# Expert stage of a hybrid backbone: packed gathers and copies at register addresses

**Profiler page.** One profiled execution on the slowest core, in us unless ns is written; L12 is line 12 of the kernel. 1 busy time (PEld: TensorE's weight loads), 2 busy tenths in 40 slices (PEclk: granted clock), 3 DMA queues, 4 the chain that ended last, 5 costly groups with the idle time before them and its releaser, 6 DMA issues. The chain is left out here.

```text
span 2184.8 us, 30834 instructions
## 1 busy us (share of the span) xinstructions
PE 1905.4 (87%) x12586; PEld 1103.6 (51%) x12586; DVE 617.1 (28%) x1531; ACT 364.0 (17%) x749; POOL 125.5 (6%) x200
## 2 busy tenths in 40 slices
PE   6998777987999999999689986778889999999994
PEld 3555555655454544544345555566545454454442
DVE  3034567452101111010122436754510101101012
ACT  1111333121110101010021123331311010101101
POOL 0002022200000000000000112112000000000000
PEclk8999889997999999999899998999889999999997
DMA  8551000034998898989576310001389889898982
GB/s 320 213 199 47 15 1 2 30 141 180 400 379 349 354 376 355 376 346 379 219 283 231 135 49 1 1 16 35 120 344 387 354 354 376 353 377 344 375 355 97
DMA packets 43729, 506.35 MB, mean 232 GB/s; under 512 B 5104, under 2 KB 7152, under 8 KB 8688
## 3 DMA queue, kind: packets, MB, share of 16 engines
q1 hardware_dynamic: 41472, 502.98, 57.1%
q10 hardware_dynamic: 2160, 2.03, 0.3%
HBM read 502.90 MB, written 2.10 MB: 231 GB/s over the span
## 5 line engine op out<-in xcount | busy, mean ns | idle before, releaser
L1583 PE MATMUL bank<-arena 128*64 128x512 f32 x2048 | 447.1, 594 | 0.0
L1583 PEld LDWEIGHTS bank<-arena 128*64 128x64 f32 x2048 | 141.3, 136 | 281.4 <-issue 277.5
L1598 PE MATMUL bank<-arena 128*64 128x512 f32 x1024 | 226.8, 594 | 22.5 <-ACT arena L1694 20.8
L478 PE MATMUL bank<-arena 128*128 128x385 f32 x704 | 242.6, 502 | 4.2 <-ACT arena L914 4.2
L1561 PE MATMUL bank<-arena 128*128 128x128 f32 x1536 | 190.6, 282 | 45.3 <-DVE arena L1678 23.8
L1561 PEld LDWEIGHTS bank<-arena 128*128 128x128 f32 x1536 | 179.1, 194 | 78.6 <-DVE arena L1678 50.2
L478 PEld LDWEIGHTS bank<-arena 128*128 128x128 f32 x704 | 135.4, 196 | 96.7 <-issue 12.1
L1590 PE MATMUL bank<-arena 128*128 128x384 f32 (+2 forms) x768 | 174.9, 384 | 1.8 <-DVE arena L1678 1.8
L875 POOL TENSOR_TENSOR arena<-arena,const 128x256 f32<-128x256 f32 x168 | 123.4, 759 | 699.0 <-DVE arena L1219 565.3
L1590 PEld LDWEIGHTS bank<-arena 128*128 128x128 f32 x768 | 123.3, 190 | 59.8 <-issue 27.8
L1598 PEld LDWEIGHTS bank<-arena 128*64 128x64 f32 x1024 | 71.8, 135 | 155.6 <-issue 128.8
(11 more groups left out here) (250 smaller groups left out, 1805.1 us busy)
## 6 DMA issues: line engine op xcount, KB each, us to landing
arena<-in_exp_w SPq DMA_DIRECT2D x198, 2048.0 KB, 12.3
arena<-in_w_mod SPq DMA_DIRECT2D x48, 1024.0 KB, 5.8
arena<-in_w_in SPq DMA_DIRECT2D x22, 1024.0 KB, 8.3
arena<-in_w_out SPq DMA_DIRECT2D x8, 768.0 KB, 4.2
const<-in_const SPq DMA_DIRECT2D x1, 2213.5 KB, 10.9
arena<-in_w_rest SPq DMA_DIRECT2D x2, 1024.0 KB, 4.8
x_sb<-in_xT SPq DMA_DIRECT2D x1, 1536.0 KB, 6.2
out_yT<-arena SPq DMA_DIRECT2D x1, 1536.0 KB, 5.1
```

The lines of the kernel that those rows point to most:

```text
L478: last = mm(b[:, 0:W - 2], w[:, c, j * P:(j + 1) * P], hT[:, c, 1:W - 1], start=(c == 0), stop=(c == KC - 1))
L1583: last = mm(b[HALF[j], :], Xg[:, c, j, :], unit[2 * m + j][:, c * DE:(c + 1) * DE], start=(c == 0), stop=(c == KC - 1))
L1598: last = mm(b[HALF[j], :], hidT[:, f_, j, :], unit[4 + j][:, lo:lo + 512], start=(f_ == 0), stop=(f_ == FC - 1))
```

**Timings so far.**

| | before |
|---|---|
| median of 3 runs | 2186.44 us |
| profiled execution | 2184.8 us span, one execution |
| PE busy | 1905.4 us, 87% |
| PEld busy | 1103.6 us, 51% |
| DVE busy | 617.1 us, 28% |
| ACT busy | 364.0 us, 17% |
| HBM read | 502.90 MB |

**Task.**

```python
def grouped_expert_mlp(xf, e_idx, e_w, w1, w3, w2):
    ...
    flat_e = e_idx.reshape(-1)
    order = jnp.argsort(flat_e)
    ...
    xb = x_pad[slot_tok].reshape(n_blocks, MOE_BLOCK, d)

    def expert_block(args):
        x_blk, e = args
        hid = jax.nn.silu(x_blk @ w1[e]) * (x_blk @ w3[e])
        return hid @ w2[e]

    yb = lax.map(expert_block, (xb, block_exp)).reshape(n_slots, d)
    y = jnp.zeros((n_tok + 1, d), xf.dtype).at[slot_tok].add(yb * slot_w[:, None])
    return y[:n_tok]
```

**Modification.** The assignments of all experts are numbered through, expert after expert (`places`: a prefix sum over the counts gives each expert its offset). Six gathers a layer, of 128 consecutive assignments each, fill a packed buffer `Xs`; the first is done before the first pair, the others in pairs 0 to 4, each in both halves. For each pair ScalarE and VectorE load the two offsets into registers and copy two ranges of 64 columns from `Xs` to `Xg`. The first six pairs are unrolled; the others are a loop and a last pair. In the pairs that gather, both halves now come ahead of the down projections.

```diff
+GATHERS = 2 * T // P
...
                 def pairs(eng, body):
 
-                    with eng.Fori(0, LAST) as i:
-                        body(i, False)
-                    body(LAST, True)
+                    for i in range(GATHERS):
+                        body(i)
+                    with eng.Fori(GATHERS, LAST) as i:
+                        body(i)
+                    body(LAST)
+
+                def gathers(i):
+
+                    return isinstance(i, int) and i < GATHERS - 1
+
+                def last(i):
+                    return isinstance(i, int) and i == LAST
 
...
+                        pe.wait_ge(sem("window_low"), i + 1)
+                        if isinstance(i, int) and i == 0:
+                            pe.wait_ge(sem("a_emptied"), 1)
+                        else:
+                            emptied_a(pe, i - 1, "down")
...
+                        emptied_b(pe, i, "up")
                         for f_ in range(FC):
-                            last = nc.tensor.transpose(bB[:, f_ * P:(f_ + 1) * P], hid[:, f_ * P:(f_ + 1) * P], ident)
-                        last.then_inc(sem("b_filled"), 1)
-                        emptied_a(pe, i, A_WT)
-                        if not last_pair:
-                            pe.wait_ge(sem("sel_ready"), i + 2)
+                            end = nc.tensor.transpose(bB[:, f_ * P:(f_ + 1) * P], hid[:, f_ * P:(f_ + 1) * P], ident)
+                        end.then_inc(sem("b_filled"), 1)
+                        emptied_a(pe, i, "wt")
+                        if gathers(i):
+                            pe.wait_ge(sem("picks_ready"), i + 2)
                             gather(0)
+                        emptied_b(pe, i, "ht")
+                        if gathers(i):
+                            gather(1)
+                            emptied_a(pe, i, "tokens")
                         for j in range(2):
                             loaded(i, 2, j)
-                        emptied_b(pe, i, B_HT)
-                        if not last_pair:
-                            emptied_a(pe, i, A_TOK)
-                        down(i, 0, last_pair)
-                        down(i, 1, last_pair)
-                        if not last_pair:
-                            emptied_b(pe, i, B_DOWN)
-                            gather(1)
-
-                    pe.wait_ge(sem("sel_ready"), 1)
+                        down(0)
+                        if gathers(i):
+                            emptied_b(pe, i, "tokens")
+                        down(1)
+
+                    def body(i):
+                        up(i)
+                        if not (isinstance(i, int) and i == 0):
+                            scatter()
+                        rest(i)
+
+                    pe.wait_ge(sem("picks_ready"), 1)
                     gather(0)
                     gather(1)
-                    up(0)
-                    rest(0, False)
-                    with pe.Fori(1, LAST) as i:
-                        up(i)
-                        scatter()
-                        rest(i, False)
-                    up(LAST)
-                    scatter()
-                    rest(LAST, True)
-                    emptied_a(pe, LAST, A_DOWN - 1)
-                    emptied_b(pe, LAST, B_DOWN)
+                    pairs(pe, body)
+                    emptied_a(pe, LAST, "down")
+                    emptied_b(pe, LAST, "down")
                     scatter()
 
                 @block.vector
                 def _(dve):
                     v = nc.vector
-
-                    def select(i):
-
-                        pair = bass.ds(i * 2, 2)
-                        iota = ck("iota", SLOTS)[:, None, :].to_broadcast([P, 2, SLOTS])
+                    L = Lane(dve, "round_steps")
+                    tt, ts, stt = v.tensor_tensor, v.tensor_scalar, v.scalar_tensor_tensor
+
+                    def places():
+
+
+
+                        L.step(ts(kept, count[:, :], 0.0, float(SLOTS), ALU.max, ALU.min), hold=False)
+                        L.step(ts(inside, pos3, 0.0, float(SLOTS - 1), ALU.max, ALU.min))
+                        L.step(v.tensor_tensor_scan(first, ck("ones", N_EXP), kept, 0.0, ALU.mult, ALU.add), hold=False)
+                        L.step(tt(inside, inside, pos3, ALU.is_equal))
+                        L.step(tt(offs, first, kept, ALU.subtract))
+                        L.sig(v.tensor_copy(offs_i[:, :], offs), "offsets_ready", hold=False)
+                        L.step(tt(rank, pos3, offs[:, None, :].to_broadcast([P, TILES, N_EXP]), ALU.add))
+                        L.step(stt(rank, rank, 1.0, inside, ALU.add, ALU.mult))
+                        L.step(v.reduce_max(place[:, 0, :], rank, AX.X), hold=False)
+                        L.step(v.reduce_sum(place[:, 1, :], rank, AX.X))
+                        L.step(tt(place[:, 1, :], place[:, 1, :], place[:, 0, :], ALU.subtract))
+                        L.step(ts(place, place, -1.0, None, ALU.add))
+
+                    def picks(k):
+
+                        iota = ck("iota", P)
+                        if k:
+                            L.step(ts(place, place, float(-P), None, ALU.add))
                         for t in range(TILES):
-                            ins = v.tensor_tensor(Sel[:, t, :, :], iota,
-                                                  pos3[:, t, pair][:, :, None].to_broadcast([P, 2, SLOTS]), ALU.is_equal)
-                        ins.then_inc(sem("sel_ready"), 1)
-                        dve.wait_ge(sem("sel_ready"), i + 1)
-
-                    def tokens(i, k):
-                        full_b(dve, i, k)
-                        v.tensor_copy(Xg[:, 4:8, :, :].rearrange("p c j s -> p c (j s)"),
-                                      bB[:, :].rearrange("p (c s) -> p c s", c=4)).then_inc(sem("b_emptied"), 1)
-
-                    def body(i, last_pair):
-                        pair = bass.ds(i * 2, 2)
+                            L.step(ts(pick_at[:, t, :], iota, place[:, 0, t:t + 1], None, ALU.is_equal), hold=t == TILES - 1)
                         for t in range(TILES):
-                            ins = v.tensor_tensor(Wsel[:, t, :, :], Sel[:, t, :, :],
-                                                  wall3[:, t, pair][:, :, None].to_broadcast([P, 2, SLOTS]), ALU.mult)
+                            ins = stt(pick_at[:, t, :], iota, place[:, 1, t:t + 1], pick_at[:, t, :], ALU.is_equal, ALU.add)
+                            if t < TILES - 1:
+                                L.step(ins, hold=False)
+                            else:
+                                L.sig(ins, "picks_ready", hold=False)
+
+                    def tokens(k):
+                        ins = v.tensor_copy(Xs[:, 4:8, k * P:(k + 1) * P], bB[:, :].rearrange("p (c s) -> p c s", c=4))
+                        ins.then_inc(sem("b_emptied"), 1)
+
+                    def window(i):
+
+                        if isinstance(i, int) and i < GATHERS:
+                            dve.wait_ge(sem("b_emptied"), fills(B_FILLS, i - 1, "tokens") if i else 1)
+                        for j in range(2):
+                            off = dve.value_load(offs_i[0:1, bass.ds(i * 2 + j, 1)], min_val=0, max_val=2 * T)
+                            ins = v.tensor_copy(Xg[:, 4:8, j, :], Xs[:, 4:8, bass.ds(off, SLOTS)])
+                        ins.then_inc(sem("window_high"), 1)
+
+                    def body(i):
+                        for t in range(TILES):
+                            for j in range(2):
+                                at_ = bass.ds(i * 2 + j, 1)
+                                ins = ts(Wsel[:, t, j, :], ck("iota", SLOTS), pos3[:, t, at_], wall3[:, t, at_],
+                                         ALU.is_equal, ALU.mult)
                         ins.then_inc(sem("wsel_ready"), 1)
-                        if not last_pair:
-                            dve.wait_ge(sem("wsel_ready"), i + 1)
-                            select(i + 1)
-                        full_b(dve, i, B_UP)
-                        emptied_a(dve, i, A_UP)
+                        if gathers(i):
+                            picks(i + 1)
+                        full_b(dve, i, "up")
+                        emptied_a(dve, i, "up")
                         v.tensor_tensor(hid, sil, bB[:, :], ALU.mult).then_inc(sem("b_emptied"), 1)
-                        full_b(dve, i, B_HT)
+                        full_b(dve, i, "ht")
                         v.tensor_copy(hidT.rearrange("p f j s -> p (f j s)"), bB[:, :]).then_inc(sem("b_emptied"), 1)
-                        full_b(dve, i, B_DOWN)
+                        if gathers(i):
+                            full_b(dve, i, "tokens")
+                            tokens(i + 1)
+                        if not last(i):
+                            window(i + 1)
+                        full_b(dve, i, "down")
                         v.tensor_copy(yg[:, 512:], bB[:, :]).then_inc(sem("b_emptied"), 1)
```

(174 more changed lines are left out.)

**Effect.** Faster: a run takes 5.6% less time than it did.

The changed kernel took 2066.12 us (median of four runs, 2062.87 to 2067.97) against 2186.37 us before: a ratio of 0.9442, 95% interval 0.9428 to 0.9455, 120 us less. The profiled execution has a span of 2061.1 us, 123.7 us less than the 2184.8 us of before.

What follows compares the result with a forecast made beforehand. TensorE bounds the expert stage before, weight transfers after. Per layer 47 us from ten pairs plus 7 us from five, less about 4 us at the start: net 50, 100 in two; with transfers ahead 2,084 us, between 2,055 and 2,118.

Steps and rivals of the forecast that it cites:

- the limit passes from TensorE to the weight transfers: Expert stage, pairs without gathers: transfers become the limit, a pair takes 30 us, some 2 us of gain lost waiting for weights.
- TensorE's own period: Pairs without gathers: TensorE's time per pair falls from 34.73 to about 28.0 us.
- The rate of the transfers: Weight fetches, 12.58 MB a pair: 423 to 429 GB/s gives about 29.5 us; 30 us taken, engines being 0.88 busy.
- Pairs that run ahead: First pairs, running on transfers already ahead: forecast time falls from about 2,086 to 2,084 us.
- Pairs that still gather: Five pairs a layer keep a gather but hide two hand-offs, about 1.4 us each, 7 us a layer.
- The start of the stage: Expert stage start: prefix sums, picks and first windows make it about 4 us longer.
- Copies at register addresses off the path: Window copies run on VectorE and ScalarE during TensorE's down projections, so they add no time to the path.
- The other side: Transfers not sustained above about 350 GB/s: a pair takes 36 us, kernel ends near 2,215 us; slower given 0.04.

**Why the prediction was right.**

**What made the kernel faster.** TensorE set the pace of a pair of experts, and it lost work and waits: ten of the sixteen pairs of a layer fell from 34.73 to 28.96 us on average, and four that still gather from 34.73 to 32.70 us. Taken one after the other, two parts of the change gain about the same. The order alone (both gather halves ahead of the down projections), put into the kernel before with all its gathers, brought it from 2189 to 2127.8 us, 61 us. Dropping the gathers of ten pairs a layer brings 67 us: with them put back, the changed kernel took 2133.6 instead of 2066.1 us. Preparing and copying the packed tokens takes about 6 us back, as the difference between 2133.6 and 2127.8 us shows.

This division holds only if the order is counted first. In a pair without gathers there is no order left to change: by the account of the first layer's stage, the pairs that still gather give 10.15 us a layer (20 us in two) and the ten that do not 57.69 us (115 us in two). Dropping the gathers in the old order was not run.

**Where the gain stops.** Right as forecast: the limit passes from TensorE to the weight transfers. A steady pair takes 29.37 us and its up projections wait 1.3 us for weights in every pair; with a sixth of a pair's bytes left out a pair took 27.83 us and the kernel 2039 us. So the transfers keep 27 us of the gain. The same bytes left out of the kernel before saved nothing: its pairs took 34.74 us instead of 34.73 us (2195 us in one run, longer outside the pairs).

**TensorE's own period.** Forecast at about 28.0 us: 34.73 us less one gather half, the wait ahead of it, and an earlier start of the down projections, right after the copy of the hidden values. Measured: 27.80 and 27.83 us in the first two pairs without a gather, and 27.8 us in every such pair once a sixth of the bytes was left out.

**The rate of the transfers: the largest miss.** The prediction read 423 to 429 GB/s from the slices of the trace before in which transfers queued without a break, got 29.5 us a pair from it, and then took 30 us because the transfer engines were already 0.88 busy. The margin was not needed. The 0.88 were gaps between loads, and not a lower rate; two windows of 2 us in a pair before (stretch, its length, busy time of PE, PEld, DVE, ACT and POOL, clock, DMA share, GB/s) show a full rate and, at the end of the down projections, a stretch in which nothing moved:

```profile
665.25:667.25 2.00, 2.00 (x12) 0.63 (x10) 0.00 (x0) 0.00 (x0) 0.00 (x0) 1.00 1.01 434
...
691.25:693.25 2.00, 1.21 (x7) 0.28 (x4) 0.69 (x1) 0.00 (x0) 0.00 (x0) 1.00 0.00 0
```

With the queue always full the chip gave 428 to 429 GB/s and the pair took 29.37 us. For ten pairs and two layers that is 0.63 us x 20 = 13 us, the largest of the differences behind the 18 us between forecast and result. With the second layer taken like the first, the gathering pairs and the pairs that run ahead gave about 6 us each beyond their terms and the last pairs took 3 us; that comes to 22 us, and the other 4 us are not accounted for.

The Trainium skill, page "DMA: Bandwidth & Descriptors", section "Where 436 GB/s comes from", gives 435 GB/s as the ceiling of the ports to SBUF and says that the memory side, about 358 GB/s, binds for transfers from HBM, though it sets a measured 425 GB/s for 16 MB beside it. The trace agrees with the first figure (428 GB/s sustained for some 290 us) and not with the second; an estimate from that page's 358 GB/s is 35.1 us for a pair, by which dropping the gathers would have brought nothing.

**Pairs that run ahead.** The prediction gave 2 us in all to the first pairs without a gather, whose weights are fetched ahead. In each layer two pairs take about 27.8 us and a third 28.1 to 28.5 us instead of 29.37 us: some 4 us a layer. It comes back in part at the end: the last pair became 1.5 us longer, since its up projections too stop for 1.36 us before their second half. With a sixth of the bytes left out that stop is gone (all idle time ahead of the up projections fell from 21.6 to 0.0 us), so it is a wait for weights. It was not in the sum.

**Pairs that still gather.** Forecast 1.4 us each by two hidden waits of TensorE for a copy; measured 2.03 us (34.73 to 32.70). All three waits of the old order, 0.22, 0.69 and 0.79 us, are gone, 1.70 us together; the two gather halves in one run take 5.62 us instead of twice 2.94 us.

**The start of the stage.** Forecast about 4 us a layer longer; measured 3.78 us until the first up projections.

**Copies at register addresses off the path.** Right: in a steady pair they end 5.7 us before the up projections that read them, and pairs of 27.83 us contain them.

**The other side.** The kernel was to become slower if the transfers could not hold more than 350 GB/s. Their dips to about 300 GB/s were gaps between loads; they were gone from the first pairs without a gather on, where TensorE freed the buffers before the queue ran dry.

**What to carry to other kernels.**

When the engine that sets the pace gets faster, take the next limit from the stretches in which the other resource has work queued, and not from its mean share: 0.88 busy with gaps between loads still meant the full 428 GB/s. Before dropping work, look at its order: two pieces of work that wait for different engines, placed back to back so that each covers the copy of the other, brought 61 us here with no work dropped, half as much as the whole change. After such a change, ask which of the two limits a pair now meets: in the steady pairs here TensorE already waits for weights, so less work for it should bring nothing there (not run), while a sixth fewer bytes brought 27 us.

**What the runs showed of the hardware.**

The transfers kept 428 to 429 GB/s over seven steady pairs in a row, with TensorE 0.93 busy and the clock at 1.00 of its full level (2.4 GHz); the transfers did not slow the matmuls visibly: the 64 matmuls of a pair's up projections took 13.94 us in a pair at 426 GB/s, 13.94 us at 374 GB/s, where a sixth of the bytes was left out, and 13.97 us in the kernel before at 362 GB/s. A window, a register load and a copy twice on each of two engines, cost ScalarE about 1.4 us and VectorE 1.3 us: copies of 0.42 and 0.29 us and gaps of 0.2 to 0.55 us ahead of each. A side effect: a load of ScalarE's table (1.28 us) that stood in front of nearly every pair's SiLU before, 30 times, is there only twice in the changed kernel; with only the order of the gathers changed it was still there 30 times and the kernel gained 61 us all the same, so that gain does not come from it.
